# Prompt attention: the causal mask of the diagonal block, added in PSUM by VectorE or by a product on TensorE

### What does this kernel compute?

```python
def block(args):                       # one block of 128 queries, i = 0..7
    qb, cqb, i = args
    qpos = i * Q_BLOCK + jnp.arange(Q_BLOCK)
    s = jnp.einsum('bqhd,bkhd->bhqk', qb, k).astype(jnp.float32) * scale
    s = s + jnp.swapaxes(cqb, 1, 2)[..., None] - ck[:, :, None, :]
    s = jnp.where(kpos[None, :] <= qpos[:, None], s, NEG_INF)
    p = jax.nn.softmax(s, axis=-1)
    return jnp.einsum('bhqk,bkhd->bqhd', p.astype(v.dtype), v)
```

### What was edited?

The product of an identity with the mask (both bf16), which ended each score step on TensorE, is taken out. VectorE instead adds the mask (now float32) to the 128x128 diagonal block in PSUM, drains, and then takes the row maximum as before.

```diff
@@ -107,8 +107,7 @@
         ident = sb(es, "ident", [P, P])
         ones = sb(es, "ones", [P, P])
         tri = sb(es, "tri", [P, P])
-        identb = sb(es, "identb", [P, P], BF16)
-        maskb = sb(es, "maskb", [P, P], BF16)
+        maskb = sb(es, "maskb", [P, P])
         same = sb(es, "same", [NS, NS])
         maskQ = sb(es, "maskQ", [NS, NS], BF16)
         GT = sb(es, "GT", [P, KC, G_N])
@@ -480,7 +479,6 @@
             v = maskQ[:, :].rearrange("p (b t) -> p b t", b=DB)
             g.affine_select(out=v, in_=v, compare_op=ALU.is_ge, fill=NEG, base=DS - 1,
                             pattern=[[DS, DB], [0, DS]], channel_multiplier=-1)
-            g.tensor_copy(identb[:, :], ident[:, :])
             g.drain().then_inc(sems["const_ready"], 1)
 
             def gain(par, r, count, done=None):
@@ -712,9 +710,8 @@
                 for c0 in range(0, n, 512):
                     w = min(512, n - c0)
                     mm(out[:, c0:c0 + w], QA[:, hh, q], KA[:, hh, c0:c0 + w], start=True, stop=False)
-                    mm(out[:, c0:c0 + w], QB[:, hh, q], KB[:, hh, c0:c0 + w], start=False, stop=(c0 + 512 < n))
-
-                mm(out[:, qb * P:n], identb[:, :], maskb[:, :], start=False, stop=True).then_inc(sems["score"], 1)
+                    last = mm(out[:, c0:c0 + w], QB[:, hh, q], KB[:, hh, c0:c0 + w], start=False, stop=True)
+                last.then_inc(sems["score"], 1)
 
             def turn_p(j, hh, grp, kb, more):
 
@@ -1407,6 +1404,9 @@
             def row_max(j, hh, qb):
                 n = (qb + 1) * P
                 ve.wait_ge(sems["score"], START["score"] + 16 * j + 8 * hh + qb + 1)
+                own = score_bank(qb)[:, qb * P:n]
+                tt_(own, own, maskb[:, :], ALU.add)
+                ve.drain()
                 ve.reduce_max(small[:, qb:qb + 1], score_bank(qb)[:, 0:n], AXX, negate=True).then_inc(sems["rowmax"], 1)
 
             def row_sum(j, hh, qb):
```

### What did one profiled run look like?

The page is one execution under the profiler, slowest core; times in us unless marked ns, Lnnn a source line. Parts: engine busy times, 40 slices in busy tenths (PEclk is TensorE's granted clock), DMA queues, the critical chain, the costliest instruction groups (busy, mean ns, idle before and its releaser), DMA issues.

```text
span 1943.1 us, 33338 instructions
## 1 busy us (share of the span) xinstructions
PE 1765.1 (91%) x11871; PEld 1611.6 (83%) x11871; DVE 885.6 (46%) x1379; ACT 721.3 (37%) x1174; POOL 265.3 (14%) x229
## 2 busy tenths in 40 slices
PE   3699999999999958999999999999779999899997
PEld 2699999999989948888888888888656666699997
DVE  5722222224253374555555556555544444523543
ACT  3311211112043233565656555565533233401432
POOL 1311111110000021222222122222110000000010
PEclk7999999999999979999999999999869999899998
DMA  3011111111211023211101021110318778721102
GB/s 127 23 45 45 47 50 47 45 44 44 72 41 42 8 97 92 57 46 34 56 23 59 19 78 45 34 56 23 132 51 307 265 269 327 276 86 57 41 27 92
DMA packets 163424, 161.57 MB, mean 83 GB/s; under 512 B 18188, under 2 KB 140172, under 8 KB 163126
## 3 DMA queue, kind: packets, MB, share of 16 engines
q1 hardware_dynamic: 163382, 161.03, 24.9%
HBM read 137.20 MB, written 23.80 MB: 83 GB/s over the span
## 4 chain that ended last, share of the span: by engine, by line
PE 73%; DVE 10%; ACT 6%; issue 5%; DVEq 3%; ACTq 2%; POOL 1%; DMA 0%; SPq 0%; POOLq 0%
PE PS L560 14%; PE PS L562 14%; PE PS L561 14%; PE PS L684 4%; PE PS L686 3%; PE PS L685 3%; PE PS L743 3%; PE PS L790 3%; PE PS L731 2%; DVE small L1410 2%; PE PS L857 2%; PE PS L714 2%; PE PS L812 2%; DVE pTl L1421 1%; DVE Hlo L1261 1%
## 5 line engine op out<-in xcount | busy, mean ns | idle before, releaser
L560 PE MATMUL PS<-Hhi,w_hi 128*128 128x364 f32 (+1 forms) x1560 | 519.3, 333 | 58.7 <-DVE Hlo L1261 57.6
L562 PE MATMUL PS<-Hhi,w_lo 128*128 128x364 f32 (+1 forms) x1560 | 515.8, 331 | 0.0
L561 PE MATMUL PS<-Hlo,w_hi 128*128 128x364 f32 (+1 forms) x1560 | 513.4, 329 | 0.0
L560 PEld LDWEIGHTS PS<-Hhi,w_hi 128*128 128x128 f32 x1560 | 297.2, 190 | 66.2 <-issue 44.2
L561 PEld LDWEIGHTS PS<-Hlo,w_hi 128*128 128x128 f32 x1560 | 296.6, 190 | 0.0
L562 PEld LDWEIGHTS PS<-Hhi,w_lo 128*128 128x128 f32 x1560 | 296.1, 190 | 0.0
L684 PE MATMUL PS<-Hhi,w_hi 128*128 128x364 f32 (+1 forms) x768 | 274.0, 357 | 0.1
L686 PE MATMUL PS<-Hhi,w_lo 128*128 128x364 f32 (+1 forms) x768 | 252.4, 329 | 0.0
L685 PE MATMUL PS<-Hlo,w_hi 128*128 128x364 f32 (+1 forms) x768 | 251.8, 328 | 0.0
L490 POOL TENSOR_TENSOR w_raw<-w_raw,GT 128x1024 f32<-128x1024 f32 x65 | 128.6, 1980 | 692.8 <-DMA w_raw<-in_w_kv 383.2
L937 ACT ACTIVATE w_hi<-w_raw 128x1024 fp32r<-128x1024 f32 (+1 forms) x97 | 105.8, 1091 | 293.4 <-PE PS L562 289.4
(11 more groups left out here) (230 smaller groups left out, 2286.3 us busy)
## 6 DMA issues: line engine op xcount, KB each, us to landing
Kpages<-in_cache_k SPq DMA_DIRECT2D x64, 512.0 KB, 5.7
Vpages<-in_cache_v SPq DMA_DIRECT2D x64, 512.0 KB, 5.5
w_raw<-in_w_in_a SPq DMA_DIRECT2D x64, 256.0 KB, 3.0
w_raw<-in_w_ple_gate SPq DMA_DIRECT2D x16, 512.0 KB, 3.7
w_raw<-in_w_kv SPq DMA_DIRECT2D x32, 256.0 KB, 3.1
w_raw<-in_w_in_b SPq DMA_DIRECT2D x32, 256.0 KB, 3.0
parked_x<-X SPq DMA_DIRECT2D x8, 544.0 KB, 5.0
X<-parked_x SPq DMA_DIRECT2D x8, 544.0 KB, 7.7
```

What stands on the lines that cost most here:

```text
L560: mm(out, wh, hi[:, k, s:e], start=(k == 0), stop=False)
L561: mm(out, wh, lo[:, k, s:e], start=False, stop=False)
L562: last = mm(out, wl, hi[:, k, s:e], start=False, stop=(k == nk - 1))
```

### What were the times without the change?

| | before |
|---|---|
| median of three runs | 1946.63 us (1946.03 to 1947.12) |
| span of the profiled execution | 1943.1 us |
| busy TensorE / VectorE / ScalarE / GpSimd | 1765.1 / 885.6 / 721.3 / 265.3 us |
| prompt attention, 1024 to 1106 us (one pair): TensorE / VectorE / ScalarE busy of 82 us | 78.12 / 46.93 / 46.95 us |
| same, all pairs but the last: TensorE busy of 82 us | 77.2 to 79.0 us |
| last pair, 1352 to 1435 us: TensorE busy of 83 us, granted clock | 62.36 us, 0.79 |
| TensorE's waits in 777 to 1435 us: L743 for VectorE's pTl, L714 for the exponential | 34.3 us, 7.1 us |
| the same two in the last pair | 7.1 us, 6.8 us |

### Did it help?

Change in run time: +1.7%.

The kernel with the change takes 1979.63 us (1979.16 to 1981.82) against 1946.72 us, 1.017 times the time before (95% interval 1.0157 to 1.0182). It is slower by about 33 us, where about 5 us less was forecast. A later series gave 1976.06 against 1948.41 us, 1.0148 times (1.0130 to 1.0167).

A forecast was written before the change was run, and what follows sets the result against it. TensorE was taken to set the pace in the paired middle of the prompt attention. The sum -15.5 + 5.5 + 3 + 1 + 1.5 = -4.5 us gave 1941.5 us, with 1933 to 1953 us in 8 of 10 cases.

The forecast's parts named there:

- the later steps have slack, and lose about 1 us: Score steps after the fifth in each half pair: enough slack to absorb the longer chain, losing about 1 us in all.
- The chain's growth: Scores to exponential: VectorE's addition (0.29 us) and drain (0.1 us), less 0.07 us earlier maximum start, add about 0.32 us.
- the term for the fifth score step: Fifth step already waits for the fourth's exponential: 16 half pairs pay 0.35 us each, 5.5 us; V's staging adds 3 us.
- everything else: Remaining costs: about 1 us in the later steps and 1.5 us in the last half pair, which has no projections.
- The saving: Mask products on TensorE: 0.04 + 0.08 = 0.12 us saved for each of 128, about 15.5 us.
- a mask product saved there is time saved: Paired middle of prompt attention: removing TensorE work shortens the time, unless TensorE then waits for the longer chain to the exponential.
- TensorE sets the pace: it is busy 77 to 79 of every 82 us: Paired middle of prompt attention: TensorE is the limit, as projection matmuls are interleaved with the score steps.
- The way to the other side: VectorE's queue piles up every half pair; three or four of eight score steps wait 0.4 us: 22 us lost, 1953 us.

### Why was the prediction wrong?

The main cause of the loss: VectorE's addition with its drain lengthens the series scores, row maximum, exponential, next scores by 0.37 us at every query block, and in the loop over the head pairs several score steps start just when that series lets them. Added alone, with the mask product kept on TensorE, it lengthened the attention (first score product to last reciprocal, 653.7 us before) by 27.6 us and took the kernel to 1976.0 us; the whole change lengthened the attention by 26.0 us.

The prediction's sum set 11 us of cost against 15.5 us of saving, 4.5 us less (which gives 1942.1 us; the 1941.5 us put down lie 0.6 us below it). Cost alone was 27.6 us, 16.6 us more; beside it the saving was worth 1.6 us, 13.9 us less. Both together are the 30.5 us between forecast and measured attention.

**The failing step: "the later steps have slack, and lose about 1 us".** The sixth step has (in the loop it was late in no run); the seventh, the eighth and the turn behind them have little or none. With the addition alone these three came later by 1.90 us a pair, 13.3 us over the seven pairs of the loop. Before, the timeline of one first half shows, from the exponential of the sixth block to the eighth score step:

```profile
1045.44 0.90 ACT L1059 ACTIVATE Pb<-PS,small 128x768 f32<-128x768 f32 x1 [1.77 <-DVE small L1410]
...
1046.33 1.05 ACT L937 ACTIVATE w_hi<-w_raw 128x1024 fp32r<-128x1024 f32 x1
...
1047.41 1.23 DVE L1232 TENSOR_TENSOR w_lo<-w_raw,w_hi 128x1024 fp32r<-128x1024 f32 x1 [2.00 <-ACT w_hi L937]
1048.56 0.42 DVE L1421 TENSOR_TENSOR pTl<-PS,pTh 128x256 fp32r<-128x256 f32 x1
1048.89 0.15 DVE L1415 RECIPROCAL small<-small 128x1 f32<-128x1 f32 x1
1048.96 1.07 DVE L1410 TENSOR_REDUCE small<-PS 128x1 f32<-128x896 f32 x1
...
1050.06 1.01 ACT L1059 ACTIVATE Pb<-PS,small 128x896 f32<-128x896 f32 x1 [2.41 <-DVE small L1410]
...
1050.97 0.19 ACT L1059 ACTIVATION_READ_ACCUMULATOR Pb<-PS,small 128x1 f32 x1
...
1051.12 0.27 PE L731 MATMUL PS<-ident,Pb 128*128 128x128 f32 x1
...
1051.21 0.49 PE L714 MATMUL PS<-KA,QA 128*128 128x512 f32 x1
```

The exponential of the seventh block ends at 1051.16 us (1050.97 + 0.19), and the eighth score step starts 0.05 us later. No wait is shown at L714, because the row of the turn ahead of it (L731) runs on to 1051.39 us. After the change the same stretch reads:

```profile
1059.19 0.90 ACT L1056 ACTIVATE Pb<-PS,small 128x768 f32<-128x768 f32 x1 [2.14 <-DVE small L1410]
...
1060.08 1.05 ACT L934 ACTIVATE w_hi<-w_raw 128x1024 fp32r<-128x1024 f32 x1
...
1061.16 1.23 DVE L1229 TENSOR_TENSOR w_lo<-w_raw,w_hi 128x1024 fp32r<-128x1024 f32 x1 [2.01 <-ACT w_hi L934]
1062.30 0.42 DVE L1421 TENSOR_TENSOR pTl<-PS,pTh 128x256 fp32r<-128x256 f32 x1
1062.63 0.15 DVE L1415 RECIPROCAL small<-small 128x1 f32<-128x1 f32 x1
1062.70 0.28 DVE L1408 TENSOR_TENSOR PS<-PS,maskb 128x128 f32<-128x128 f32 x1
1063.06 1.09 DVE L1410 TENSOR_REDUCE small<-PS 128x1 f32<-128x896 f32 x1
...
1064.19 1.01 ACT L1056 ACTIVATE Pb<-PS,small 128x896 f32<-128x896 f32 x1 [2.79 <-DVE small L1410]
1065.09 0.19 ACT L1056 ACTIVATION_READ_ACCUMULATOR Pb<-PS,small 128x1 f32 x1
...
1065.34 0.50 PE L712 MATMUL PS<-KA,QA 128*128 128x512 f32 x1 [0.58 <-ACT Pb L1056]
```

Here the row shows the wait, and the step starts 0.06 us behind the exponential's end (1065.28 us). Before the change it started as close: it had no slack, and the exponential already set it.

The series before it is longer than one block. ScalarE takes w_hi (a rounded copy of the projection's weights) only behind the sixth block's exponential, VectorE takes w_lo (what the rounding left) only behind w_hi, and the seventh block's maximum stands behind w_lo, a subtraction and a reciprocal in VectorE's queue. So the additions of the sixth and the seventh block both delay the eighth score step: it comes 0.74 us later in first halves. With the same amount of VectorE work put behind the row maximum that step lost nothing in first halves, 0.05 us in second ones, and the attention 10.2 us instead of 27.6. By this comparison about 17 of the 27.6 us are the place in the series, and about 10 us VectorE's time in its queue.

**The chain's growth, 0.32 us forecast.** The forecast put addition and drain at 0.39 us and took off 0.07 us for the product no longer waited for. In the last half pair, which has no projections, the addition alone lengthened each link of the series by 0.37 us; with the product gone as well the links from the fifth to the eighth score step are 0.24 us longer. The addition took 0.29 us as forecast, and the maximum starts about 0.37 us behind its start. The forecast's addition and drain were thus of the right size, and so was the term for the fifth score step: 8.5 us forecast for its 16 waits and VectorE's work on V beside them, 8.4 us measured with the addition alone (first and second halves of seven pairs, 7 x (0.66 + 0.38), and of the last, 0.74 + 0.37). The 2.5 us for everything else were 19.2 us.

**The saving, 15.5 us forecast.** The product did hold TensorE, by 0.07 to 0.13 us between the first four score steps; at 0.11 us, 128 of them are 14 us. But "a mask product saved there is time saved" failed as well. With the mask simply left out the attention was only 4.1 us shorter: TensorE reached the next wait earlier and stood longer in it. The kernel's time was the same (1.0004 times, 0.9995 to 1.0014), since in that profile the rest was 8.1 us longer. With the addition there, leaving the product out was worth 1.6 us of attention.

**The first step, "TensorE sets the pace: it is busy 77 to 79 of every 82 us".** This share says little here. After the change the matmul rows of a pair still fill about 78 of 86 us. The Trainium skill, "Perfetto Trace Analysis", Identifying the Most-Contended Engine, warns that matmul busy time is no good measure of how close a kernel is to its roofline, because pipelined matmuls look smaller in the trace. It is no good measure here either, but for the opposite reason: matmul rows of 0.33 us follow one another every 0.17 us, so a row's last 0.16 us can cover a wait. The eighth score step came 0.74 us later where its row shows 0.58 us of idle time.

The way to the other side that the prediction named was the right one (VectorE's queue holds up three or four of eight score steps, 22 us lost, where 27.6 us were); its net of 1953 us was too small mainly because it set the full 15.5 us of saving against the loss.

Of the 33 us between the first medians, 26 lie in the attention in both profiles of the change. The remainder lies outside and varies: 10.9 us in one profile, 4.8 us in the other. It goes with TensorE's granted clock. Ahead of the attention, where the two profiles are 3.3 and 3.8 us longer, 20 us ran at 0.83 of full speed, against 1.00 before. Behind it, where the first profile is 7.6 us longer, 21 us ran at 0.51, against 0.84 before and 0.92 in the second profile, which is 1.0 us longer there. Why the clock fell is open.

### What carries over to other kernels?

Before an operation is moved from a busy engine into a dependent series, measure the slack at each link: from the end of the releaser to the start of the waiter, not the idle time that the waiter shows. A link that shows no idle time can still have no slack (0.05 us here, the distance of a step that waits) and takes the whole of any lengthening, and work saved on an engine that meets such a link soon after is given back there. In queues that are worked in order, count also what the lengthened step holds up behind it: two additions in one loop through two engines came out as one delay of 0.74 us.

### What was not expected of the hardware?

The addition and its drain cost more than the addition's own row. In the kernel before, a copy starts 0.20 us behind the start of a 0.28 us row maximum, with no drain between; in the changed kernel the row maximum starts 0.35 to 0.38 us behind the start of a 0.28 to 0.30 us addition. The Trainium skill, "VectorE: DVE Perf Modes", The DRAIN you can't avoid, says that an operation that is not held starts before the one in front of it has emptied the pipe; the first of these pairs agrees. How much of the 0.37 us is the drain, and how much the maximum's dependence on the sum, is not shown: a version without the drain was not tried.

Before the attention, where no kernel here differs in what it computes, the first score product came at 776.6 us in the three kernels whose TensorE program is that of before, and at 778.7 to 780.4 us in the five profiles with mask products taken out. The granted clock of 440 to 460 us goes with it. The windows view, kernel before (stretch, its length, busy time of PE, PEld, DVE, ACT and POOL, granted clock, DMA share, GB/s):

```profile
440.00:460.00 20.00, 16.72 (x102) 16.43 (x101) 11.04 (x12) 9.07 (x9) 0.00 (x0) 1.00 0.09 26
```

and the changed kernel:

```profile
440.00:460.00 20.00, 16.73 (x86) 16.43 (x85) 11.17 (x11) 9.06 (x9) 0.00 (x0) 0.83 0.09 26
```

In both, TensorE stood idle for 3.3 us in this stretch; in the changed kernel a part of it then ran at the lower of the two levels (1.2 instead of 2.4 GHz), 0.83 on average. Why it fell there in five profiles and not in the other three is open; it was not tried.

Behind the attention there is a second such place. The 21 us that start 15 us behind the last reciprocal, in the kernel before and in the first profile of the change:

```profile
1445.30:1466.30 21.00, 18.34 (x119) 11.60 (x120) 8.35 (x22) 4.23 (x8) 0.00 (x0) 0.84 0.79 280
```

```profile
1474.60:1495.60 21.00, 19.25 (x69) 11.45 (x70) 6.05 (x18) 2.39 (x4) 0.00 (x0) 0.51 0.78 287
```

At 0.51 TensorE got through 69 matmuls, at 0.84 through 119. The granted clock of this stretch is 0.51 or 0.52 in the three profiles whose part behind the attention takes 518.6 to 520.4 us, and 0.84 to 0.92 in the five where it takes 512.8 to 514.0 us.
